# One decoder layer on eight cores: earlier slab release, a reordered vector queue and a later bank claim

**Profiler page.** One profiled execution on the slowest core, in us unless ns is written; L12 is line 12 of the kernel. 1 busy time (PEld: TensorE's weight loads), 2 busy tenths in 40 slices (PEclk: granted clock), 3 DMA queues, 4 the chain that ended last, 5 costly groups with the idle time before them and its releaser, 6 DMA issues.

```text
span 354.8 us, 5607 instructions; the slowest of 8 cores (348.5 to 354.8 us)
## 1 busy us (share of the span) xinstructions
PE 325.6 (92%) x2178; PEld 257.0 (72%) x2178; DVE 220.7 (62%) x434; ACT 172.6 (49%) x321; POOL 6.7 (2%) x17
## 2 busy tenths in 40 slices
PE   0698999999999889889999989998999999999992
PEld 0597886899999668666768646655777777778871
DVE  2889652646243475742773086889776777777675
ACT  2664364332134556654054155468835565666550
POOL 0000000000302000000000000000000000000000
PEclk9999999999999999999999699998999999999998
DMA  7989301730999921433588019999999999999401
GB/s 218 321 233 347 130 3 29 210 118 2 272 313 345 318 80 64 145 118 121 155 227 239 1 61 315 311 344 343 317 341 338 337 343 355 317 345 340 173 1 36
DMA packets 12231, 76.49 MB, mean 216 GB/s; under 512 B 1794, under 2 KB 2434, under 8 KB 3629
## 3 DMA queue, kind: packets, MB, share of 16 engines
q1 hardware_dynamic: 11191, 71.08, 61.6%
q0 software_dynamic: 720, 4.72, 4.3%
q10 hardware_dynamic: 294, 0.33, 0.4%
HBM read 75.34 MB, written 0.79 MB: 215 GB/s over the span
## 4 chain that ended last, share of the span: by engine, by line
PE 79%; DVE 10%; ACT 4%; DMA 3%; issue 2%; SPq 0%; DVEq 0%; ACTq 0%
PE PS L1502 13%; PE PS L1946 11%; PE PS L1990 8%; PE PS L1590 7%; PE PS L1767 4%; PE PS L1742 4%; PE PS L1771 4%; PE PS L1768 4%; DMA sb<-w_c 3%; PE PS L1966 3%; PE PS L1971 3%; PE PS L1962 3%; PE PS L1683 2%; PE PS L1849 2%; PE PS L1794 2%
## 5 line engine op out<-in xcount | busy, mean ns | idle before, releaser
L1502 PE MATMUL PS<-sb,sb 128*128 128x266 f32 (+3 forms) x312 | 48.6, 314 | 1.1 <-DVE sb L1070 1.1
L1502 PEld LDWEIGHTS PS<-sb,sb 128*128 128x128 f32 x312 | 43.8, 189 | 5.6 <-issue 2.5
L1946 PEld LDWEIGHTS PS<-sb,sb 128*128 128x128 f32 x352 | 43.0, 193 | 4.3 <-ACT sb L957 1.4
L1946 PE MATMUL PS<-sb,sb 128*128 128x112 f32 (+1 forms) x352 | 43.0, 276 | 1.3 <-DVE sb L1379 1.3
L1214 DVE TENSOR_TENSOR sb<-sb,sb 128x1024 fp32r<-128x1024 f32 x32 | 38.3, 1218 | 5.5 <-ACT sb L824 5.4
L824 ACT ACTIVATE sb<-sb 128x1024 fp32r<-128x1024 f32 x32 | 32.9, 1054 | 10.1 <-PE PS L1771 4.0
L1414 DVE TENSOR_TENSOR sb<-sb,sb 128x1024 fp32r<-128x1024 f32 x22 | 26.9, 1225 | 14.8 <-ACT sb L982 14.7
L982 ACT ACTIVATE sb<-sb 128x1024 fp32r<-128x1024 f32 x22 | 23.3, 1058 | 25.4 <-PE PS L1990 25.4
L1990 PE MATMUL PS<-sb,sb 128*67 128x512 f32 x132 | 34.4, 397 | 0.5 <-DVE sb L1407 0.5
L1362 DVE TENSOR_TENSOR sb<-sb,sb 128x1024 fp32r<-128x1024 f32 x22 | 26.7, 1223 | 6.7 <-ACT sb L946 6.7
L1767 PE MATMUL PS<-sb,sb 128*67 128x512 f32 x64 | 26.3, 412 | 1.3 <-DVE sb L1309 1.3
(11 more groups left out here) (250 smaller groups left out, 487.6 us busy)
## 6 DMA issues: line engine op xcount, KB each, us to landing
sb<-w_all SPq DMA_DIRECT2D x50, 1024.0 KB, 15.8
sb<-w_own SPq DMA_DIRECT2D x10, 1024.0 KB, 15.8
sb<-x_rows SPq DMA_DIRECT2D x4, 512.0 KB, 10.6
sb<-consts SPq DMA_DIRECT2D x1, 1959.0 KB, 29.7
sb<-w_c SPq DMA_DIRECT2D x1, 1152.0 KB, 12.2
sb<-w_ukv SPq DMA_DIRECT2D x1, 1024.0 KB, 30.6
sb<-state SPq DMA_DIRECT2D x1, 256.0 KB, 5.4
state_s_out<-sb SPq DMA_DIRECT2D x1, 256.0 KB, 5.9
```

The lines of the kernel that those rows point to most:

```text
L1502: i = T.matmul(out, x, w, start=k == 0 and n == 0, stop=k == KT - 1 and n == 2)
L1946: i = T.matmul(bank(f % 2, n), block_of(f, k), X2W[:, NO * k:NO * k + n], start=nth == 0, stop=nth == KT - 1)
```

**Timings so far.**

| What | Value |
|---|---|
| Median of 3 runs | 356.59 us (355.51 to 382.03) |
| The profiled execution | 356.56 us |
| Its span, slowest core (cores 348.5 to 354.8) | 354.8 us |
| TensorE matmul busy | 325.6 us (92%) |
| VectorE busy | 220.7 us (62%) |
| ScalarE busy | 172.6 us (49%) |
| Chain that ended last: TensorE, VectorE, ScalarE, DMA | 79%, 10%, 4%, 3% |
| HBM traffic over the span | 215 GB/s |

**Reference program.**

```python
def mla_prompt(q_nope, q_rope, c, k_rope, w_uk, w_uv):
    ...
        s = jnp.einsum('bqhn,bkhn->bhqk', qn, k_nope) + jnp.einsum('bqhr,bkr->bhqk', qr, k_rope)
        s = jnp.where(k_pos[None, :] <= qp[:, None], s.astype(jnp.float32) * scale, -jnp.inf)
        p = jax.nn.softmax(s, axis=-1).astype(v.dtype)
        return jnp.einsum('bhqk,bkhv->bqhv', p, v)

def mixer_merge(attn_o, ret_o, ga, gb, w_attn_out, w_ret_out, w_o):
    m = jax.nn.sigmoid(ga) * (attn_o @ w_attn_out) + jax.nn.sigmoid(gb) * (ret_o @ w_ret_out)
    return m @ w_o

def conv_ffn(x, prev, w_ffn_in, conv_w, conv_b, w_ffn_out):
    t = x.shape[1]
    a, g = jnp.split(x @ w_ffn_in, 2, axis=-1)
    ap = jnp.concatenate([prev.astype(a.dtype), a], axis=1)
    acc = conv_b
    for j in range(CONV_W):
        acc = acc + conv_w[j] * ap[:, j:j + t]
    h = jax.nn.gelu(acc) * g
    return h @ w_ffn_out, ap[:, -(CONV_W - 1):]

# the layer, for the prompt and for the samples:
h = xn @ w_in                 # query latent, kv latent, rope key, retention q / k / v / gate, two branch gates
xp = layer_norm(ALPHA * xp + mix, ln1_g[i], ln1_b[i])
f, c_state = conv_ffn(xp, conv0, w_ffn_in[i], conv_w[i], conv_b[i], w_ffn_out[i])
xp = layer_norm(ALPHA * xp + f, ln2_g[i], ln2_b[i])
```

**Modification.** Three places are edited. A load into a slot that held k0 or k1 waits for VectorE's low part of that slab, and no longer for TensorE's last product with it. In the loop, VectorE makes the low part for the next pass between the row maximum and the scaling of the probabilities, where before it came behind the scaling. TensorE claims banks 4 and 5 for the FFN's output at f = 2, ahead of the first output product, where before it claimed them ahead of step 0; the claim waits for the last of the x2 evacuations of either bank. Inside step 0 each product still waits for its own piece of x2.

```diff
             def slab_load(i):
...
-                if before[i] is not None:
+                if before[i] is not None and SLABS[before[i]][1] in ("k0", "k1"):
+
+                    sp.wait_ge(dve_done, after(dve_done, f"{SLABS[before[i]][1]} low"))
+                elif before[i] is not None:
 
                     sp.wait_ge(pe_done, after(pe_done, f"used {SLABS[before[i]][1]}"))
...
             for h in range(HEADS):
                 if h < UNITS:
                     scores(h)
+                mix_lower(h + 1)
+                if h < UNITS:
                     probs(h)
-                mix_lower(h + 1)
                 j = 2 * h + 1
                 dve.wait_ge(pe_done, after(pe_done, f"pages turned {j}"))
...
-            take((4, 5))
             for f in range(FT):
                 ffn_in(f)
                 if f and (f == 2 or f % 4 == 0):
                     gate_turn(f // 4)
                 for p in gate_parts(f):
                     gate_part(p)
+                if f == 2:
+                    take((4, 5))
                 if f == 3:
```

**Outcome.** The edit saved 1.1% of the run time.

The changed kernel takes 352.16 us (median of 4 runs, 351.61 to 353.43) against 356.53 us for the kernel before beside it; the ratio is 0.9892 with a 95% interval of 0.9853 to 0.9931, so it is faster by 2.5 to 5.2 us. One run of the kernel before at 382.03 us was disturbed and is left out of the ratio. The profiled execution took 352.12 us.

The account below looks back on a forecast made before the run. TensorE was taken to bound all three places, so only its idle time could be won. From 356.6 us, 2.1 (loop), 1.2 (wait) and 0.7 (clock) were subtracted, with 0 for the release, giving 352.6 us, range 349.8 to 355.6 us.

Parts of the forecast that it names:

- The slab release, forecast at 0: First q product to first score product: loads start ten to twenty microseconds earlier, but TensorE never waited for them; 0 us.
- The feared collision of loads at the loop's start: Loop start: earlier loads and page fetches collide, pages or first gate slabs land late, costing 3 us; time about 357.5 us.
- The loop, forecast at 2.1 us: Loop passes 0 to 4: low part in VectorE's idle time brings the second page's copy forward; 2.1 us won.
- 1.2 us for the wait: FFN step 0: without the claim, products start with the first x2 pieces, saving about 1.2 of TensorE's 1.3 us wait.
- 0.7 us for the clock: FFN start: granted clock 0.86 over 8 us loses about 1.1 us; closing the gap saves 0.7 us of it.
- The gain reaches the end: FFN behind step 0: TensorE is busy without a gap, so the gain won earlier carries through to the kernel's end.

**Why the prediction was right in its time and where its steps were wrong.**

The forecast was 352.6 us, and 352.16 us was measured. The main cause is two parts of about the same worth: the reordered vector queue in the loop, which alone brought the time to 0.9957 of the kernel before (0.9928 to 0.9987), and the later claim of two PSUM banks, which alone brought it to 0.9954 (0.9932 to 0.9977). Their product is 0.9911, and both together, without the slab release, measured 0.9931 (0.9908 to 0.9954) and, on another chip, 0.9913 (0.9893 to 0.9932). The whole change, timed a second time, measured 0.9906 (0.9880 to 0.9932), so its gain is about 3.3 to 3.9 us, with an interval of about 1 us or more to either side.

The profiled slowest cores of the two kernels must not be subtracted to find the cause. Of the 4.5 us between them (core 3 before, core 0 after) the loop gave 2.2 us; the stage between the loop and the turn of x2 gave 3.4 us, though the change does not touch it (78.1 us at a granted clock of 0.96, and 74.7 us at 1.00); and the FFN took 1.0 us more (107.2 and 108.2 us). The worth of the parts comes from the kernels with one part alone.

**The slab release, forecast at 0 because TensorE never waited for these slabs: right in the time, not on every core.** Alone it measured 1.0004 (0.9973 to 1.0035). It emptied the DMA while the q slabs were used (share 0.76 in place of 0.96). On the slowest core TensorE had not waited there, but on core 7 of the kernel before it waited 0.7 us for a slab, and the stretch from the first q product to the first score product took 33.3 us. In the six profiles without the release that stretch took 32.6 us or more on 11 of 48 cores; in the four with it, it took 32.3 to 32.4 us on all 32. So the release took away a wait of single cores, and what that is worth in time is not resolved. The feared collision of loads at the loop's start did not come.

**The loop, forecast at 2.1 us for moving VectorE's low part ahead of the scaling: right.** The low part of 1.22 us moved into the time in which VectorE had waited for the exponential, so the copy of the second cache page came earlier and TensorE's next page turn no longer waited for it. The loop went from 41.9 to 39.6 us on nearly every core (41.8 to 42.3 before, 39.5 to 39.8 after), with the reordering alone as with the whole change; the time fell by 1.5 us (0.5 to 2.6) with the reordering alone. Passes without a softmax kept their waits, as forecast: 2.2 us of 4.1 us were left on the slowest core.

**The claim of the two banks moved behind the first FFN steps, forecast at 1.2 us for the wait and 0.7 us for the clock: the mechanism was right, both terms were mis-sized.** The wait ahead of the FFN fell from 1.3 to 0.3 us, since the first piece of x2 has still to be waited for, and the first FFN product came 0.9 us earlier. About 0.2 us of that was lost a few products later, where a gate product waited for VectorE's low part of its slab (the start at 239.62 us on core 3 of the changed kernel, 0.63 us behind the pair before it where such pairs start 0.46 us apart). On cores whose clock had not fallen the stretch from the x2 turn to the last output product so shrank from 105.6 to 104.9 us, by 0.7 us. The clock was worth more, and not on every core: in the three kernels with the early claim and nothing put into its wait (the kernel before, the reordered loop alone, the release alone) the granted clock fell behind the standstill on 13 of 24 cores, which cost 1.6 us on ten of them (107.1 us in place of 105.6) and 3.2 us on three (108.7 us). In six profiles with the late claim it fell on none of 48. With the early claim left in place and five products put into the wait, it fell on none of 8, though the FFN started as late as before: the standstill lowered the clock. The Trainium skill, in TensorE: Matmul & The Clock Gate, Part 1: The HAM clock gate, says that the clock has two levels, 1.2 and 2.4 GHz, set by how busy TensorE has been; the trace agrees, with pairs of 512-column products at 1.05 us and then 0.63 us on one core. The claim alone was worth 1.6 us of time (0.8 to 2.4), against 1.9 us in the forecast.

**"The gain reaches the end", since TensorE had no gap in the FFN: wrong on about half of the cores.** The FFN runs with the DMA full (share 1.00 to 1.01 from 250 to 300 us on the 8 cores of the kernel before), and with TensorE earlier and faster the gate slabs arrive too late on some cores. In the changed kernel the FFN took 104.8 to 104.9 us on four cores and 106.1 to 108.2 us on the others. The waits of ScalarE for DMA show it; core 0, the slowest:

```profile
ACT sb L949 <- DMA sb<-w_all: 23.2, 9, 6.1
```

In the kernel before, the same line of core 0 (its number was L946) was:

```profile
ACT sb L946 <- DMA sb<-w_all: 2.2, 1, 2.2
```

The most on any core of the kernel before was 7.6 us.

With half of each FFN slab left unloaded, the FFN took 104.8 to 105.0 us on all cores. So it was partly luck that the forecast's time was met so closely, by errors that offset one another: on the cores where it had fallen, the clock gave more than was counted, the wait gave less, and the slabs took some back. How much time the slab waits cost in all is not resolved: without those bytes the ratio was 0.9872 (0.9835 to 0.9909), with them 0.9892 (0.9853 to 0.9931) and 0.9906 (0.9880 to 0.9932).

**What to carry to other kernels.**

When an in-order engine waits for another engine's result, put work that is ready into that wait, if what stands behind it feeds the bottleneck; its worth is the bottleneck's waits in just those passes. Claim an output buffer at the first instruction that writes it, not ahead of a loop: an early claim can be a wait that costs twice, once for itself and once for the clock behind it. Before counting a gain through a later stage, look at that stage's DMA share: at 1.00 it can take part of the gain back. Read a stage on all cores before calling its wait nothing: the slowest core's trace can hide a wait that another core has.

**What the runs showed of the hardware that was not expected.**

A standstill of 1.25 us behind eight short transposes lowered TensorE's clock on about half of the cores (13 of 24, in three kernels that have it alike), and cost 1.6 to 3.2 us where it did. A single mean clock of a whole core (0.983 to 0.996) hides this; the windows of each core show it.

Once the clock held, the 8 cores differed by up to 3.4 us in the FFN though they move the same bytes: in the changed kernel's profile ScalarE waited 23.2 and 13.4 us for gate slabs on cores 0 and 1, 19.7 and 8.8 on cores 2 and 3, 6.0 and 22.9 on cores 4 and 5, 3.4 and 24.1 on cores 6 and 7. One core of each of these pairs waits longer, and which one it is changes from profile to profile. The windows of core 0 of the changed kernel:

```profile
234.80:249.80 15.00, 14.62 (x96) 11.04 (x96) 14.00 (x25) 12.50 (x25) 0.00 (x0) 1.00 1.00 332
250.00:300.00 50.00, 49.03 (x312) 37.47 (x311) 33.31 (x69) 28.25 (x54) 0.00 (x0) 1.00 1.00 328
```

The Trainium skill, HBM Reference, Specifications (TRN2), says that the two cores of a memory domain share its bandwidth, about 358 GB/s each. This core's loads came at 328 to 332 GB/s at a DMA share of 1.00, less than that figure; that its partner's loads hold it back, no run here shows. Why one core of a pair falls behind was not tried.

On some cores of nearly every profile (0, 1 and 3 of the kernel before, 2 and 5 of the changed one) the stage between the loop and the x2 turn takes 76.3 to 78.1 us in place of 74.7, at a granted clock of 0.96 to 0.98. The change does not touch it. The trace shows no standstill there: on core 0 of the kernel before TensorE was busy for all of the 6.50 us from 188.0 to 194.5 us at a clock of 1.00, and from 195.0 to 197.5 us the clock was 0.50. Its products there, the eight of one column ahead of the slow ones included:

```profile
192.93 1.05 PE L1853 MATMUL PS<-sb,sb 128*128 128x1 f32 x8
193.84 4.30 PE L1742 MATMUL PS<-sb,sb 128*128 128x264 f32 x10
```

On core 2, whose clock did not fall, the same products took:

```profile
194.17 1.05 PE L1853 MATMUL PS<-sb,sb 128*128 128x1 f32 x8
195.09 2.66 PE L1742 MATMUL PS<-sb,sb 128*128 128x264 f32 x10
```

What decides between the two stays open.
